# The first two units after each layer norm read unnormalised tiles, and their results are corrected in PSUM

**Profiler page.** How to read it: one execution, slowest core, us unless ns; L and a number is a source line. 1 busy time by engine, 2 the same in 40 slices (tenths; PEclk the granted TensorE clock), 3 DMA queues, 4 the chain that set the end, 5 groups by cost and what they waited for, 6 DMA issues and landing times.

```text
span 2449.8 us, 44978 instructions
## 1 busy us (share of the span) xinstructions
PE 2373.3 (97%) x19391; PEld 2245.9 (92%) x19391; DVE 1006.2 (41%) x1240; ACT 806.2 (33%) x1021; POOL 72.2 (3%) x147
## 2 busy tenths in 40 slices
PE   8999999999999999999999999999999989999997
PEld 8999999898988999999999999999887579999997
DVE  3233335454453753333335333245114775333244
ACT  3322214445444433222215222214213544222222
POOL 1000000101011000000000000000000000000000
PEclk9999999999999999999999999999999999999999
DMA  5522222445455222222222222222797922222221
GB/s 175 124 86 103 78 95 103 157 187 203 141 200 181 104 69 104 86 86 98 82 96 83 89 86 94 87 85 91 291 346 283 406 96 79 94 86 100 84 92 52
DMA packets 62311, 317.29 MB, mean 130 GB/s; under 512 B 7690, under 2 KB 7738, under 8 KB 40674
## 3 DMA queue, kind: packets, MB, share of 16 engines
q1 hardware_dynamic: 46226, 260.13, 29.3%
q0 software_dynamic: 15952, 55.22, 7.0%
HBM read 287.37 MB, written 27.95 MB: 129 GB/s over the span
## 4 chain that ended last, share of the span: by engine, by line
PE 89%; DMA 4%; DVE 3%; ACT 2%; SPq 1%; issue 1%; POOL 0%; ACTq 0%; DVEq 0%; POOLq 0%
PE PS L618 69%; PE PS L595 6%; PE PS L634 5%; DMA WR<-w_in 2%; PE PS L793 1%; PE PS L800 1%; DMA KPG<-cache_kt 1%; PE PS L908 1%; PE PS L738 1%; SPq L412 1%; PE PS L920 1%; PE PS L897 1%; PE PS L718 1%; PE PS L840 1%; DMA X<-x_t 1%
## 5 line engine op out<-in xcount | busy, mean ns | idle before, releaser
L1300 DVE TENSOR_TENSOR WL<-WR,WH 128x2048 fp32r<-128x2048 f32 x184 | 421.6, 2291 | 810.5 <-ACT WH L972 804.8
L618 PE MATMUL PS<-XH,WH 128*128 128x260 f32 x3616 | 733.8, 284 | 2.3 <-DVE HF L1423 1.7
L618 PE MATMUL PS<-XH,WL 128*128 128x260 f32 x3616 | 728.5, 283 | 0.0
L618 PE MATMUL PS<-XL,WH 128*128 128x260 f32 x3616 | 727.1, 283 | 0.0
L618 PEld LDWEIGHTS PS<-XH,WH 128*128 128x128 f32 x3616 | 557.9, 188 | 13.1 <-issue 10.6
L618 PEld LDWEIGHTS PS<-XH,WL 128*128 128x128 f32 x3616 | 557.2, 188 | 0.0
L618 PEld LDWEIGHTS PS<-XL,WH 128*128 128x128 f32 x3616 | 556.0, 188 | 0.0
L972 ACT ACTIVATE WH<-WR 128x2048 fp32r<-128x2048 f32 x179 | 341.7, 1909 | 441.9 <-PE PS L618 315.8
L618 PE MATMUL PS<-HH,WH 128*128 128x260 f32 x1344 | 273.2, 284 | 7.4 <-DVE X L1309 7.4
L618 PE MATMUL PS<-HH,WL 128*128 128x260 f32 x1344 | 270.7, 283 | 0.0
L618 PE MATMUL PS<-HL,WH 128*128 128x260 f32 x1344 | 270.4, 283 | 0.0
(11 more groups left out here) (226 smaller groups left out, 1907.2 us busy)
## 6 DMA issues: line engine op xcount, KB each, us to landing
WR<-w_in SPq DMA_DIRECT2D x88, 1024.0 KB, 4.8
WR<-w_out SPq DMA_DIRECT2D x32, 1024.0 KB, 4.9
WR<-w_ret_in SPq DMA_DIRECT2D x24, 1024.0 KB, 4.9
SB<-state POOLq DMA_DIRECT2D x32, 512.0 KB, 5.5
state_s<-SB POOLq DMA_DIRECT2D x32, 512.0 KB, 5.1
PG<-cache_kt SPq DMA_DIRECT2D x32, 512.0 KB, 5.0
KPG<-cache_kt SPq DMA_DIRECT2D x32, 512.0 KB, 7.6
PG<-cache_v SPq DMA_DIRECT2D x32, 512.0 KB, 6.0
```

What stands on the lines that cost most here:

```text
L618: mm = pe.matmul(PS[:, base + 2 * c + h, 0:HALF], w[:, r, k, c * P:c * P + P], tile(a, k0 + k, h), start=(first and k == 0 and n == 0), st ...
L1300: dve.tensor_tensor(WL[:, r, :, :], WR[:, r, :, :], WH[:, r, :, :].bitcast(F32), ALU.subtract).then_inc(lo_ready, 1)
```

**Old kernel.**

| What | us |
|---|---|
| time, median of 3 runs (2451.0 to 2451.86) | 2451.8 |
| the profiled execution's own time | 2451.59 |
| its span | 2449.8 |
| PE busy (97%) | 2373.3 |
| DVE busy (41%) | 1006.2 |
| ACT busy (33%) | 806.2 |
| one making of WL for a unit, DVE, 128x2048 | 2.29 |
| one making of WH for a unit, ACT, 128x2048 | 1.91 |
| one operation on a tile, DVE, 128x520, with PSUM or not | 0.70 |
| one operation on a tile, ACT, 128x520 | 0.64 |
| the same over two tiles at once, DVE, 128x1040 | 1.24 |
| PE idle ahead of the last units' sums (`near_mean`, `layer_norm`), 6 times | 1.6 |

**Computes.**

```python
def layer_norm(x, g, b):
    mu = jnp.mean(xf, -1, keepdims=True)
    var = jnp.mean(jnp.square(xf - mu), -1, keepdims=True)
    return ((xf - mu) * lax.rsqrt(var + LN_EPS) * g + b)

def post_norm(x, fx, g, b):
    return layer_norm(DEEPNORM_ALPHA * x + fx, g, b)

def swiglu(x, w_in, w_out):
    gate, up = jnp.split(x @ w_in, 2, axis=-1)
    return (jax.nn.silu(gate) * up) @ w_out
```

**Modification.** Before each of the five norms that a product follows, the tiles times the gain, not yet centred nor scaled, are split into RAWH and RAWL as the residual leaves them. The first two units of the next stage (`raw_pair`) multiply these, with two more columns that hold the gain and the bias, so that the products of the weights with both come out beside the rest. The sums over the partitions for the statistics are issued between the second and third k of the first raw unit. Once the statistics are there, DVE multiplies the banks by the reciprocal deviation and adds the correction (`fix`). The norm of the tiles runs meanwhile; the third unit takes XH and XL tile by tile. In the FFN's output stage the pairs of units use banks 4 to 7 and 0 to 3 by turns. The last tile of the residual is handled in two halves of 260 tokens, the last column's matmuls being ordered half by half. The loads of decode states and pages that use the memory of the raw tiles start later, and in the first retention head the turning of the keys moves into the middle of the fourth unit.

```diff
         @block.tensor
...
+                    for hs in ((0,), (1,)) if split and c else ((0, 1),):
+                        for k in range(nk):
+                            for w, a, n in ((WH, xh, 0), (WH, xl, 1), (WL, xh, 2)):
+                                for h in hs:
+                                    mm = pe.matmul(PS[:, base + 2 * c + h, 0:HALF], w[:, r, k, c * P:c * P + P],
+                                                   tile(a, k0 + k, h),
+                                                   start=(first and k == 0 and n == 0),
+                                                   stop=(last and k == nk - 1 and n == 2))
+                        mm.then_inc(early_done if hs == (0,) else half_done, 1)
...
+            def raw_pair(n, u):
+                hi, lo = raw_hi(n), raw_lo(n)
+                for r in range(2):
+                    pe.wait_ge(lo_ready, u + r + 2)
+                    for c in range(2):
+                        if r == 0:
+                            pe.wait_ge(res_done[c], 4 * n + 4)
+                        elif c == 0:
+                            pe.wait_ge(msq_ready, 2 * n + 2)
+                        else:
+                            pe.wait_ge(rs_ready, 3 * n + 1)
+                        for k in range(KT):
+                            if r == 0 and c == 0:
+                                if k == 2:
+                                    layer_norm(n)
+                                pe.wait_ge(rawl_ready, 10 * n + (k + 2 if k < 7 else 10))
+                            for w, a, part in ((WH, hi, 0), (WH, lo, 1), (WL, hi, 2)):
                                 for h in range(2):
...
+                                    mm = pe.matmul(PS[:, 4 * r + 2 * c + h, 0:HALF + 2 * h], w[:, r, k, c * P:c * P + P],
+                                                   a[:, k, h * HALF:(h + 1) * HALF + 2 * h],
+                                                   start=(k == 0 and part == 0), stop=(k == KT - 1 and part == 2))
+                        mm.then_inc(half_done, 1)
...
+                    raw_pair(ln - 1, UB[f"in{n}"])
+                    pair(1, (gate_ready, 11 * n + 1), (xh_ready, xl_ready, KT * ln))
                 with pe.Fori(2 if n else 1, 11) as i:
                     pair(i, (h_ready, i + 11 * n))
...
+                             j % 3 == 2, (None, (h_ready, 11 * (n + 1)), (res_done, 4 * ln + 1), (res_done, 4 * ln + 2))[p],
+                             (hh_ready, hl_ready, FT * n + k0) if p == 0 else None,
+                             mid=near_mean(ln) if p == 1 and j == 3 else None, base=4 if p % 2 == 0 else 0, split=i == 1 and j == 5)
...
+            def layer_norm(n):
                 for h in range(2):
...
+                    pe.wait_ge(acc_ready, 9 * n + 8 + h)
+                    mean = over_partitions(4, ACC[:, :], (h,))
+                    pe.wait_ge(sqa_ready, 8 * n + 7 + h)
...
                 def head_unit(j):
                     free = ((g_ready, 0), (rope_in, 1), (rope_in, 2 if h else 1), (v_ready, 1), (v_ready, 2), (g_ready, 1))[j]
...
+                    unit(h * 6 + (UB["ret_in"] + j), j % 2, UK, 0, XH, XL, True, True, (free[0], h * 2 + free[1]),
+                         (xh_ready, xl_ready, KT) if h == 0 and j == 2 else None,
+                         mid=turned_keys if h == 0 and j == 3 else None)
+                def turned_keys():
+                    pe.wait_ge(rope_step, h * 12 + 12)
...
         @block.scalar
...
+            def last_squares(n):
+                act.wait_ge(sqa_ready, 8 * n + 5)
+                for h in range(2):
+                    cols = slice(h * HALF, (h + 1) * HALF)
+                    if h == 0:
+                        act.wait_ge(res_half, n + 1)
                     else:
...
+                        act.wait_ge(res_done[1], 4 * n + 4)
+                    act.activation(SQ[:, 1, cols], X[:, 7, cols], ACT.Square).then_inc(sq_ready, 1)
...
+            def raw_tiles(n, *tiles):
+                for d in tiles:
+                    act.activation(raw_hi(n)[:, d, 0:T], X[:, d, :], ACT.Copy, scale=LNG[:, n, d:d + 1]
+                                   ).then_inc(rawh_ready, 1)
...
+            def bias_tiles(n, u, r):
+                for c in range(2):
+                    act.wait_ge(half_done, 2 * (u + r) + c + 1)
+                    act.activation(ln_cols(n, 2 * r + c), PS[:, 4 * r + 2 * c + 1, HALF:HALF + 2], ACT.Copy
+                                   ).then_inc(cols_ready, 1)
+                act.wait_ge(shiftln_ready, n + 1)
+                for c in range(2):
+                    act.wait_ge(cols_ready, 4 * n + 2 * r + c + 1)
+                    if r:
+                        act.wait_ge(fixed, 4 * n + c + 1)
+                    act.activation(ln_bias(n, c), ln_shift(n), ACT.Identity, bias=ln_cols(n, 2 * r + c)[:, 1:2],
+                                   scale=ln_cols(n, 2 * r + c)[:, 0:1]).then_inc(bias_ready, 1)
...
+            def layer_norm(n, stage, first_out):
+                u = UB[stage]
+                last_squares(n)
+                raw_columns(n, 7, 8)
+                raw_tiles(n, 7)
+                ahead(u // 2, 1)
+                statistics(n)
+                apply(n, XH, xh_ready, range(4))
+                apply(n, X, x_ready, range(2))
+                ahead(u // 2 + 1, 0)
+                bias_tiles(n, u, 0)
+                apply(n, X, x_ready, range(2, 4))
+                apply(n, XH, xh_ready, range(4, KT))
+                first_out()
+                apply(n, X, x_ready, range(4, KT))
+                bias_tiles(n, u, 1)
...
         @block.vector
...
                     dve.wait_ge(cent_ready, KT * (n + 1))
...
+                base = 4 if n not in (1, 4) and d // 2 % 2 == 0 else 0
+                dve.scalar_tensor_tensor(x, tile_ps(d % 2, base), scale, x, ALU.mult, ALU.add).then_inc(res_done[d % 2], 1)
...
+                if n < 5:
+                    raw_tiles(n, 6)
+                for h in range(2):
+                    cols = slice(h * HALF, (h + 1) * HALF)
+                    if h == 0:
+                        dve.wait_ge(early_done, n + 1)
+                    else:
+                        dve.wait_ge(half_done, half + 1)
+                    x = X[:, 7, cols]
+                    done = res_done[1] if h else res_half
+                    dve.scalar_tensor_tensor(x, PS[:, 2 + h, 0:HALF], scale, x, ALU.mult, ALU.add).then_inc(done, 1)
+                    dve.wait_ge(done, 4 * n + 4 if h else n + 1)
+                    dve.wait_ge(acc_ready, 9 * n + 7)
+                    dve.tensor_tensor(ACC[:, cols], ACC[:, cols], x, ALU.add).then_inc(acc_ready, 1)
+                    dve.wait_ge(sq_ready, (KT + 1) * n + 8 + h)
+                    dve.wait_ge(sqa_ready, 8 * n + 6)
+                    dve.tensor_tensor(ACC2[:, cols], ACC2[:, cols], SQ[:, 1, cols], ALU.add).then_inc(sqa_ready, 1)
...
+            def raw_tiles(n, *tiles):
+                for d in tiles:
+                    dve.wait_ge(rawh_ready, 10 * n + (d + 2 if d < 7 else 10))
+                    dve.scalar_tensor_tensor(raw_lo(n)[:, d, 0:T], X[:, d, :], LNG[:, n, d:d + 1],
+                                             raw_hi(n)[:, d, 0:T].bitcast(F32), ALU.mult, ALU.subtract
+                                             ).then_inc(rawl_ready, 1)
...
+            def fix(n, r):
+                for c in range(2):
+                    dve.wait_ge(bias_ready, 4 * n + 2 * r + c + 1)
+                    dve.tensor_tensor(tile_ps(c, 4 * r), tile_ps(c, 4 * r), halves(ln_rs(n)), ALU.mult
+                                      ).then_inc(fix_step, 1)
+                for c in range(2):
+                    dve.wait_ge(fix_step, 4 * n + 2 * r + c + 1)
+                    dve.tensor_tensor(tile_ps(c, 4 * r), tile_ps(c, 4 * r), halves(ln_bias(n, c)), ALU.add
+                                      ).then_inc(fixed, 1)
...
+            def layer_norm(n, stage):
+                u = UB[stage] // 2
+                raw_columns(n, 7, 8)
+                raw_tiles(n, 7)
+                ahead(u, 1)
+                variance(n)
+                off(n, (0, 1))
+                off(n, (2, 3))
+                scale(n, (0, 1))
+                scale(n, (2, 3))
+                off(n, (4, 5))
+                off(n, (6, 7))
+                dve.scalar_tensor_tensor(ln_shift(n), ln_mean(n), -1.0, ln_rs(n), ALU.mult, ALU.mult
+                                         ).then_inc(shiftln_ready, 1)
+                scale(n, (4, 5))
+                scale(n, (6, 7))
+                low(n, (0, 1))
+                fix(n, 0)
+                low(n, (2, 3))
+                ahead(u + 1, 0)
+                low(n, (4, 5))
+                low(n, (6, 7))
+                fix(n, 1)
...
```

More of the change, by code:

```diff
@@ L110, in trunk_kernel @@
         LNB = new("LNB", [P, 6, KT])
+        LNGB = new("LNGB", [P, 6, KT, 2])
         COL = new("COL", [P, 16])
@@ L124, in trunk_kernel, with raw_hi, raw_lo, ln_tile @@
```

(191 more changed lines are left out.)

132 lines of the change are left out of this document (62 added, 70 removed).

**Forecast.** TensorE was taken to bound the kernel, standing at each norm behind a chain of ACT and DVE. Terms 38 + 9 + 1 - 8 = 40 us gave 2412 us, range 2402 to 2429.

**After the run.** New time over old: 0.9905, so faster.

The changed kernel takes 2430.78 us (median of 4 runs: 2430.59, 2430.96, 2431.91 and once 2424.47) against 2451.83 us before: ratio 0.9905, 95% interval 0.9891 to 0.992. That is 21 us less, where 40 us less was forecast, and 1.8 us above the stated range.

What follows compares the result with a forecast made beforehand.

Steps and rivals of the forecast that it cites:

- banks by turns: Output stages: alternating banks remove most of two TensorE waits, 7.4 us and 3.9 us in all, say 9 us.
- each norm would give back 7.6 us: At each of five norms TensorE runs on with the raw pair: 9.7 - 2.1 = 7.6 us, 38 us in all.
- slow start: Behind the first norm's gap two matmuls start only every 0.43 us, twelve such pairs: 2.3 us more lost.
- 2.1 us for the sums: What remains of each norm's gap: four matmuls summing over the partitions, some 2 us.
- The last norm by halves: At the last norm, handling by halves gives 1 us.
- the allowance of 8 us: Third and fourth units: 0.5 to 1 us and 0.8 us of waits, about 8 us in all with the first head's rope.
- VectorE's list: During the raw pair DVE's work, added up, reaches the third unit's low weights at about 25 us, just when wanted.
- 0.8 us of banks: The fourth unit waits 0.8 us for banks that the third, taken tile by tile, frees only at its end.
- The feared other side: DVE and ACT lists do not fit: five 8 us hand-over stalls, 2.3 us slow starts; about 2462 us; slower overall 0.03.
- late state loads: Part of the feared case of about 2462 us: the state loads come late; no separate size given.

Runs made afterwards that it cites:

- the other four changed kernels: Changed kernel with fourth unit's weights early (2413.01 us), third unit column by column (2428.64), both edits (2414.06), or TensorE waiting for the statistics (2465.09).

**Why the kernel became faster, and by half of what was forecast.**

The main cause of the gain: TensorE no longer stands between stages. Five times the next stage's first product came 7.4 us earlier (for instance 135.78 us from the start of the first output stage to the next unit before, 127.46 after, less 0.9 us that the banks by turns gave there). With TensorE made to wait again for the reciprocal deviation ahead of the first two units (the raw pair), and to make the sums over the partitions ahead of them, it took 2465.1 us instead of 2430.8: the whole gain was gone, and 12 us more than the kernel before in the same session (2453.2).

The main cause of what was missing: the weights of the fourth unit are made too late behind four of the five norms (in retention and three FFNs). The waits for them were 11.4 us in four places, and three of these were followed by a stretch in which TensorE ran at half its clock. With these weights made earlier, in the FFNs ahead of the first product of the gate with `up` and in retention ahead of the rope (the rotation of queries and keys), the kernel took 2413.0 us instead of 2430.8; in the traces 13.4 us of the fall lie in the third and fourth units of the four places. When the third unit ran column by column, which frees its banks earlier, the waits stayed (12.0 us) and so did the time (2428.6 us): banks were not the cause there.

Point by point:

- The forecast said that each norm would give back 7.6 us, 38 us in five: 7.4 us of standing and 2.3 us of slow start, less 2.1 us for the sums. The direction and the mechanism were right. The standing went as forecast (5 x 7.4 = 37 us); but the first two units took 3.4 us more in all than before, not 0.2 us less each (25.57 to 25.07, 24.61 to 25.63, 25.06 to 25.07, 24.66 to 25.07, 24.54 to 27.05 us). The slow start had been read at the first norm alone. Two units at the full pace take 23.1 us, so at the other four norms it had cost only 1.5 to 2.0 us. In the second and fourth FFN the third unit also waited 0.4 and 0.7 us until ACT had read the first unit's results out of the banks, and in the fourth FFN the sums took 2.7 us instead of 1.6. The net is about 33 us.
- The banks by turns were put at 9 us. They gave 1.15 us at the start of each of four output stages (the rest of the FFN ahead of it 208.75 to 207.60 us) and 0.9 us within, 8 us in all. The last norm by halves was put at 1 us; the last stretch fell by 1.64 us, 0.9 of which is the banks, so it gave 0.7 us.
- The step that failed is the allowance of 8 us for the hand-over from the raw pair to the third and fourth units. The forecast added up VectorE's list only as far as the third unit's low weights. That part was right: it had them at about 25 us, and they ended 23.3 us (first norm) and 24.1 us (second FFN) behind the first raw product. For the fourth unit it counted only 0.8 us of banks. The third and fourth units together (for Q all that lies between its second unit and K) took 20 us more than before: 7.9 in retention, 3.9, 2.2 and 3.9 in the FFNs, 2.3 in Q. The critical item was the next one on the list. It stands behind the correction of the second raw unit, which cannot begin before that unit ends; in the second FFN its making ended at 938.7, 13.8 us after the third unit began, and the third unit lasts only 11.5 us.
- Of the 2.3 us in Q, 0.7 are the wait for banks. The other 1.6 us lie behind the four units, where the granted clock read 0.50 in the changed kernel and 1.00 in the one with the weights early, where nothing was changed (first line the changed kernel; stretch in us, length, busy time, clock, DMA share, GB/s):

```profile
1723.80:1727.20 3.40, 3.40 (x33) 0.50 0.35 141
1711.00:1714.50 3.50, 3.50 (x47) 1.00 0.60 240
```

- In the profiled execution K, V and attention took 4.2 us more than before (238.43 to 242.65). In the other four changed kernels, which differ only around the norms, they took 238.4 to 239.2. One of the four executions of the changed kernel took 2424.47 us, 6 us less than the rest, and only one of the others has a trace; whether these 4.2 us belong to the change is not shown.
- With 33 + 8 + 0.7 - 20 - 4 the sum is 18 us; the rest to the 20.6 us by which the span fell lies in the first FFN (1.1 us beyond the banks) and the stage ahead of the fourth FFN (1.5 us, which in the traces with the weights early or by columns are not there).
- The feared other side (stalls of 8 us at each of the five hand-overs, then the slow pace, about 2462 us) was the right place with too large a size: 5.65 us from start to start in retention, 2.2 to 2.35 us in the FFNs. Its stated terms, five times 8 + 2.3 us against the gains of 48 us, give 2455 us; for the late state loads that should make up the rest no price was given.

With the weights early, the third and fourth units still cost 5 us more than before, 1.5 us of it in retention. There the fourth unit waited until ACT had read the third unit's results (VT) out of the banks; timeline of the kernel with the weights early:

```profile
434.66 0.48 PE L664 MATMUL PS<-XH,WH 128*128 128x260 f32 x2 [1.46 <-ACT VT L1242]
```

ACT's VT stood behind its copy RX at 432.92, which had waited 6.93 us for VectorE's rope of the queries. Whether another order there would return it was not tried.

**What to carry to other kernels.**

When a wait is taken out of an engine's path, follow the list of the engines that feed it until they have caught up, item by item, each with the moment at which it is wanted; the item that stalls is the first one that sits behind something that can only begin late. Work whose inputs have long been there (here the splitting of weights) should stand in the queue ahead of work that waits for another engine. A wait put back by itself is a cheap way to learn what its removal is worth.

**What the runs showed of the hardware.**

Stalls of TensorE cost more than their length in some places and not in others. Windows of TensorE (stretch in us, its length, busy time with count, granted clock, DMA share, GB/s), changed kernel, right behind the stalls ahead of the fourth unit in the second, third and fourth FFN, one in attention, and one at the start of retention's output stage:

```profile
938.80:942.10 3.30, 3.30 (x15) 0.50 0.64 209
1325.60:1329.00 3.40, 3.38 (x28) 1.00 0.64 219
2065.10:2068.40 3.30, 3.30 (x18) 0.50 0.91 320
1860.30:1870.50 10.20, 9.28 (x49) 0.50 0.90 316
...
802.20:805.60 3.40, 3.40 (x19) 0.50 0.29 111
```

With the weights early, the same places but attention:

```profile
929.80:933.20 3.40, 3.40 (x29) 1.00 0.14 58
1313.80:1317.20 3.40, 3.40 (x28) 1.00 0.08 34
2046.80:2050.20 3.40, 3.40 (x28) 1.00 0.09 36
...
794.50:798.00 3.50, 3.44 (x29) 1.00 0.60 233
```

Ahead of the fourth unit, stalls of 2.35 and 2.33 us (from start to start) were followed by a stretch at the lower of two levels (0.50, 1.2 GHz instead of 2.4), one of 2.20 us was not, and those of about 1 us that the early weights left were not. At the lower level the fourth unit took 13.14 us, otherwise 11.6. The length of the stall alone does not decide it: at the start of retention's output stage TensorE stood for 2.79 us in the changed kernel and for 2.81 us with the weights early, and the clock fell in the first and not in the second. That stage took 98.52 us in the first and 97.03 us in the second. Behind Q the two kernels differ in the same way after 1.02 us in both (the two windows shown above). In attention, behind 2.72 us of idling, the clock read 0.50 for 10 us. The Trainium skill, page "TensorE: Matmul & The Clock Gate", part 1 ("The HAM clock gate"), states that a gate with two levels sets the clock by how busy the engine has been recently; the two levels and the stalls ahead of them agree with it. Why stalls of nearly one length did and did not lower it, these runs do not show.
